# Three normalisations and a weight split moved to GpSimd, and token halves made by column half

**Trace summary.** The page is one execution under the profiler, slowest core; times in us unless marked ns, Lnnn a source line. Parts: engine busy times, 40 slices in busy tenths (PEclk is TensorE's granted clock), DMA queues, the critical chain, the costliest instruction groups (busy, mean ns, idle before and its releaser), DMA issues.

```text
span 383.6 us, 4053 instructions; the slowest of 8 cores (375.3 to 383.6 us)
## 1 busy us (share of the span) xinstructions
PE 266.6 (70%) x1387; PEld 141.0 (37%) x1387; DVE 241.7 (63%) x602; ACT 115.4 (30%) x246; POOL 83.4 (22%) x84
## 2 busy tenths in 40 slices
PE   3889988999999979886608366265662456666850
PEld 3457878895997434643101000010010110001420
DVE  3898996466796751381898454994448954444461
ACT  1739434748869810104211000310001200000020
POOL 0000000000040100251405344144343164434000
PEclk9989998999999969998957755576556575555995
DMA  7999995883989999959999999999999999999920
GB/s 189 329 331 313 336 320 214 232 258 95 296 271 313 282 280 355 298 167 296 335 342 342 339 343 345 343 338 317 338 340 338 342 340 342 349 346 319 339 119 27
DMA packets 22423, 112.75 MB, mean 294 GB/s; under 512 B 2930, under 2 KB 3186, under 8 KB 14082
## 3 DMA queue, kind: packets, MB, share of 16 engines
q0 software_dynamic: 11008, 73.93, 57.6%
q1 hardware_dynamic: 11106, 38.45, 31.8%
q10 hardware_dynamic: 288, 0.11, 0.1%
HBM read 111.70 MB, written 0.26 MB: 292 GB/s over the span
## 4 chain that ended last, share of the span: by engine, by line
DMA 34%; PE 32%; DVE 21%; issue 6%; ACT 3%; POOL 1%; SPq 0%; DVEq 0%
DMA uv<-uv_d,idx 33%; PE ps L409 12%; PE ps L402 5%; PE ps L404 5%; PE ps L403 5%; DVE X L1004 2%; DMA htok<-xs_d 2%; PE ps L438 1%; DVE M L1034 1%; POOL uv L386 1%; DVE wlo L903 1%; PE ps L611 1%; PE ps L539 1%; DVE diag L1234 1%; DVE X L1032 1%
## 5 line engine op out<-in xcount | busy, mean ns | idle before, releaser
L409 PE MATMUL ps<-uv,diag 128*64 128x512 f32 x256 | 99.3, 882 | 83.3 <-DVE diag L1234 82.8
L1227 DVE CUSTOM_DVE_ANT_0 junk<-h1dup,uv 128x1024 f32<-128x1024 f32 x64 | 78.5, 1226 | 66.0 <-DMA uv<-uv_d,idx 65.7
L386 POOL DMA_INDIRECT uv<-uv_d,idx x63 | 73.0, 1159 | 119.3 <-PE ps L409 105.7
L409 PEld LDWEIGHTS ps<-uv,diag 128*64 128x64 f32 x256 | 17.4, 178 | 161.7 <-DVE diag L1234 158.2
L872 ACT ACTIVATE gz<-z 128x1 f32<-128x1 f32 x64 | 13.0, 203 | 148.0 <-DVE z L1227 148.0
L402 PE MATMUL ps<-ht_hi,whi 128*128 128x256 f32 (+1 forms) x128 | 37.8, 295 | 1.5 <-DVE ht_lo L911 1.5
L404 PE MATMUL ps<-ht_hi,wlo 128*128 128x256 f32 (+1 forms) x128 | 37.2, 291 | 0.0
L403 PE MATMUL ps<-ht_lo,whi 128*128 128x256 f32 (+1 forms) x128 | 37.0, 289 | 0.0
L363 POOL DMA_DIRECT2D wo<-wo_d x8 | 4.5, 574 | 108.1 <-PE ps L404 108.1
L402 PEld LDWEIGHTS ps<-ht_hi,whi 128*128 128x128 f32 x128 | 24.9, 194 | 4.8 <-issue 2.4
L403 PEld LDWEIGHTS ps<-ht_lo,whi 128*128 128x128 f32 x128 | 24.9, 195 | 0.0
(11 more groups left out here) (177 smaller groups left out, 370.5 us busy)
## 6 DMA issues: line engine op xcount, KB each, us to landing
ring<-wgl_d SPq DMA_DIRECT2D x16, 512.0 KB, 18.9
ring<-wq_d SPq DMA_DIRECT2D x16, 512.0 KB, 21.2
ring<-wrnn_d SPq DMA_DIRECT2D x12, 512.0 KB, 14.7
ring<-wgr_d SPq DMA_DIRECT2D x8, 512.0 KB, 15.0
ring<-wpa_d SPq DMA_DIRECT2D x8, 512.0 KB, 8.8
wo<-wo_d POOLq DMA_DIRECT2D x8, 512.0 KB, 11.2
ring<-wxp_d SPq DMA_DIRECT2D x4, 512.0 KB, 15.4
ring<-wpb_d SPq DMA_DIRECT2D x4, 512.0 KB, 5.5
```

The lines of the kernel that those rows point to most:

```text
L386: G.indirect_dma_start(uv[:, j % BUFS, :], None, uv_d, bass.IndirectOffsetOnAxis(ap=idx[:, j:j + 1], axis=0))\
L409: last = mm(ps[half * OWN:(half + 1) * OWN, bank, :], stationary, tile[:, half * HD:(half + 1) * HD], start=start, stop=stop)
L1227: V.tensor_tensor_reduce(junk[:, :], h1dup[:, :], uv[:, j % BUFS, 0:D], 1.0, 0.0, ALU.mult, ALU.add, z[:, j:j + 1]).then_inc(z_ready, 1)
```

**Old kernel.**

| what | value |
|---|---|
| time, median of 3 runs | 386.01 us (385.15 to 393.26) |
| the profiled execution's own time | 385.45 us |
| its span on the slowest core | 383.6 us |
| spans of the 8 cores | 375.3 to 383.6 us |
| PE, DVE, ACT, POOL busy | 70%, 63%, 30%, 22% |
| DMA, mean | 294 GB/s |

**Computes.**

```python
h = layer_norm(concat([meta, x]), ln_in_g, ln_in_b)              # 16 + 512 rows of 1024
proj = h @ w_in                                                  # xr, gate_r, xp, g_logits
y_a = rglru_branch(xr, gate_r, ...) @ w_proj_a                   # conv, gates, scan over time
y_b = pool_branch(xp, pool_w, pool_scale) @ w_proj_b
g = sigmoid(g_logits)
h = layer_norm(ALPHA * h + (g[..., :D] * y_a + g[..., D:] * y_b) @ w_out, ln1_g, ln1_b)
ids, wts = peer_retrieve(h, w_q, sub_keys)                       # 8 heads x 16 experts a token
ffn = sum_e wts_e * gelu(expert_u[e] . h) * expert_v[e]          # rows gathered by id
return layer_norm(ALPHA * h + ffn, ln2_g, ln2_b)[:, 16:]
```

**Change tried.** GpSimd subtracts the mean and multiplies by the reciprocal deviation for tiles 0, 1 and 2 (VectorE still makes the statistics and the reciprocal), and makes both halves of the first recurrent weight tile. The tiles' halves are split in the order of SPLIT_ORDER, chunks 0 to 3 of tiles 1 and 2 ahead of chunks 4 to 7, and the first x unit begins when the first two are there. The first recurrent weight moves from third to first in the stream. TensorE transposes three tiles in a row, multiplies gr tiles 0 to 2, makes twelve more warming transposes of the identity, and then multiplies gr tile 3.

```diff
-SPLIT_ORDER = (1, 2, 0, 3, 4)
+SPLIT_ORDER = ((1, 0), (2, 0), (1, 1), (2, 1), (0, 0), (0, 1), (3, 0), (3, 1), (4, 0), (4, 1))
-WARM = (16, 8, 16, 3, 8)
+WARM = (16, 8, 16, 3, 8, 12)
-STREAM = ([("gr", 0), ("gr", 1), ("rnn", 0), ("gr", 2), ("rnn", 1)] + [("gr", k) for k in range(3, C)]
+STREAM = ([("rnn", 0), ("gr", 0), ("gr", 1), ("gr", 2), ("rnn", 1)] + [("gr", k) for k in range(3, C)]
...
@@ gpsimd
+            for t in range(3):
+                rows, row = TILES[t][1], tile_rows(t)
+                pool.wait_ge(rstd_ready, t + 1)
+                G.tensor_scalar(row, row, mv[0:rows, t, 0:1], rstd[0:rows, t:t + 1], ALU.subtract, ALU.mult)\
+                    .then_inc(h_ready, 1)
+
+            raw = ring[:, ring_slot(("rnn", 0)), :]
+            pool.wait_ge(*ring_full(("rnn", 0)))
+            G.tensor_scalar(whi[:, 0, :], raw, 1.0, 0.0, ALU.mult, ALU.add).then_inc(first_hi, 1)
+            pool.wait_ge(first_hi, 1)
+            G.tensor_tensor(wlo[:, 0, :], raw, whi[:, 0, :].bitcast(F32), ALU.subtract).then_inc(first_split, 1)
...
@@ tensor
             keep_warm(WARM[0], X_BANK[0])
             row_transposes(OWN_TILE)
             row_transposes(1)
+            row_transposes(2)
             pe.wait_ge(rows_act, OWN_TILE + 1)
             pe.wait_ge(rows_dve, OWN_TILE + 1)
-            own_product("gr", range(2), GR_BANK, own_rows, C)
-            row_transposes(2)
-            own_product("gr", range(2, 4), GR_BANK, own_rows, C)
-            pe.wait_ge(ht_split, 3)
+            own_product("gr", range(3), GR_BANK, own_rows, C)
+            keep_warm(WARM[5], X_BANK[0])
+            own_product("gr", range(3, 4), GR_BANK, own_rows, C)
+            pe.wait_ge(ht_split, 2)
             x_unit(0, 0)
...
@@ scalar
             deviation(OWN_TILE)
             deviation(1)
+            deviation(2)
             transposed(OWN_TILE)
             transposed(1)
-            deviation(2)
-            rows_high(1, (0,))
-            weight_high(0)
-            rows_high(1, (1,))
             transposed(2)
-            rows_high(2)
+            for b in range(2):
+                for t in (1, 2):
+                    rows_high(t, (b,))
             rows_high(OWN_TILE)
             weight_high(1)
...
@@ vector
-            row_stats(OWN_TILE)
-            row_stats(1)
-            row_norm(OWN_TILE)
-            row_norm(1)
+            for t in (OWN_TILE, 1, 2):
+                row_stats(t)
+                row_rstd(t)
             dve.wait_ge(par_in, 16)
-            transposed(OWN_TILE)
-            row_stats(2)
-            row_norm(2)
-            transposed(1)
-            transposed(2)
-            rows_low(1)
-            weight_low(0)
-            rows_low(2)
+            for t in (OWN_TILE, 1, 2):
+                transposed(t)
+            for b in range(2):
+                for t in (1, 2):
+                    rows_low(t, (b,))
             rows_low(OWN_TILE)
             weight_low(1)
```

More of the change, by code:

```diff
@@ L260, in layer @@
         used = sem("used")
+        first_hi, first_split = sem("first_hi"), sem("first_split")
         rnn_hi, rnn_split = sem("rnn_hi"), sem("rnn_split")
+        rstd_ready = sem("rstd_ready")
         dve_step, act_step = sem("dve_step"), sem("act_step")
@@ L305, in multiplied, with rnn_is_split @@
             return used, max(CONSUMED[name] for name in STREAM if name[0] == kind)
+        def rnn_is_split(m):
+            return (rnn_split, m) if m else (first_split, 1)
         def rnn_multiplied(m):
@@ L334, in stream @@
                         last = STREAM[i - RING]
-                        sp.wait_ge(rnn_split if last[0] == "rnn" else used, CONSUMED[last])
+                        sp.wait_ge(*(rnn_is_split(last[1]) if last[0] == "rnn" else (used, CONSUMED[last])))
                     sp.dma_start(ring[:, i % RING, :], source(name)).then_inc(ring_in[i % RING], 16)
@@ L463, in x_unit @@
                 u, m = X_AT[(c, half)], RNN_AT[("x", c)]
-                pe.wait_ge(rnn_split, m + 1)
+                pe.wait_ge(*rnn_is_split(m))
                 if u >= 2:
@@ L655, in transposed @@
                 if t >= 3:
-                    act.wait_ge(ht_split, 2 * (SPLIT_ORDER.index(t - 2) + 1))
+                    act.wait_ge(ht_split, SPLIT_ORDER.index((t - 2, 1)) + 1)
                 act.wait_ge(tr_done, 2 * t + 1)
@@ L891, in row_stats, with row_rstd @@
                 V.tensor_scalar(veps[0:rows, t:t + 1], mv[0:rows, t, 1:2], EPS, None, ALU.add).then_inc(var_ready, 1)
+            def row_rstd(t):
+                rows = TILES[t][1]
+                dve.wait_ge(sd_ready, t + 1)
+                V.reciprocal(rstd[0:rows, t:t + 1], sdev[0:rows, t:t + 1]).then_inc(rstd_ready, 1)
             def row_norm(t):
                 rows, row = TILES[t][1], tile_rows(t)
-                dve.wait_ge(sd_ready, t + 1)
-                ch.done(V.reciprocal(rstd[0:rows, t:t + 1], sdev[0:rows, t:t + 1]))
-                ch.wait()
+                row_rstd(t)
+                dve.wait_ge(rstd_ready, t + 1)
                 V.tensor_scalar(row, row, mv[0:rows, t, 0:1], rstd[0:rows, t:t + 1], ALU.subtract, ALU.mult)\
@@ L901, in weight_low, with rows_low @@
             def weight_low(m):
-                dve.wait_ge(rnn_hi, m + 1)
+                dve.wait_ge(rnn_hi, m)
                 V.tensor_tensor(wlo[:, m % 2, :], ring[:, ring_slot(("rnn", m)), :], whi[:, m % 2, :].bitcast(F32),
                                 ALU.subtract).then_inc(rnn_split, 1)
-            def rows_low(t):
+            def rows_low(t, parts=range(2)):
                 row, rows = TILES[t]
-                for b in range(2):
-                    dve.wait_ge(ht_hi_done, 2 * SPLIT_ORDER.index(t) + b + 1)
+                for b in parts:
+                    dve.wait_ge(ht_hi_done, SPLIT_ORDER.index((t, b)) + 1)
                     chunks = slice(b * C // 2, (b + 1) * C // 2)
```

**After the run.** Run time went up by 0.78%.

| what | before | after |
|---|---|---|
| median of 6 runs each | 386.68 us | 389.53 us |
| mean of the runs compared | 386.42 us (5) | 389.42 us (6) |
| profiled execution, its span | 385.45 us, 383.6 us | 389.63 us, 387.8 us |
| spans of the 8 cores | 375.3 to 383.6 us | 381.3 to 387.8 us |

The ratio of the means is 1.0078, 95% interval 1.0052 to 1.0104: the change costs about 3.0 us. In some executions, of the kernel before too, cores of one die, or of both, show a lower granted clock and end some per cent later: every comparison leaves such dies out, so that of the two kernels with GpSimd's multiply and add (medians 395.11 and 398.40 us, 11 of 12 runs with such a die) and of the kernel with the added forms (all 3) mostly single dies are compared.

What follows compares the result with a forecast made beforehand. The prediction took VectorE to bound the first 22 us. An earlier x unit (1.5 us) plus clock (about 1.5 us), less about 0.8 us for later gr tiles, gave 2.2 us: 386.0 to 383.8 us, range 381 to 387.

Steps and rivals of the forecast that it cites:

- The step that failed: On GpSimd, the five moved operations: each was taken to last one to three times VectorE's durations.
- A second step: First x unit's start: fourth gr tile landing at 19.05 us, then 1.08 us of products, so 20.1 us at best.
- the 1.5 us forecast: At the first x unit: a start at 20.1 us at best in place of 21.62 us, 1.5 us gained.
- The slower way that it named: GpSimd at four times VectorE's durations: weight halves end near 26.7 us, first x unit 5 us later, time 391 us.
- the time would stay within 2%: Whole kernel: a time within 2% of before, given a chance of 0.94.
- the 2.2 us forecast for the end: Kernel's end: the gain left from the start is passed on, 2.2 us, from 386.0 to 383.8 us.
- The clock term: TensorE, 22 to 34 us, clock 0.86: twelve added warming transposes and a shorter wait may save about 1.5 us more.
- Rivals: First x unit's late start, in the follow-ups: caused by the hand-over to GpSimd or the new order; no chance given.

Runs made afterwards that it cites:

- the kernel with the added forms: The kernel before, with seventeen GpSimd instructions added on an unused buffer, two passes of eight forms; slowest core's span 392.7 to 394.2 us on the dies compared.

**Why the prediction was wrong.**

**The main cause.** The change made the kernel 0.78% slower (389.42 against 386.42 us, means) because the normalisation as GpSimd got it, subtract and then multiply, takes 3.78 us for a tile of 1024 columns where VectorE took 0.81, and three of them in a row stand ahead of TensorE's work in the first 20 us. With the pair of operations alone exchanged for multiply and add, everything else of the change left in place, each took 1.2 us and the first x unit started at 21.2 us instead of 27.3 us (before: 21.9; means of the 8 cores).

**The step that failed** was the price: no row showed such an operation on GpSimd, and the prediction took one to three times VectorE's durations for it. It was 3.78 / 0.81 = 4.7 times. At three times, the third normalisation would have ended near 15.3 us by an estimate from its start at 8.06 us, no later than VectorE's at 15.67; so the prediction's sum had no term for GpSimd's row. It ended at 19.39 us. The bound of one to three times did hold for the two other instructions that moved: the weight's high half took 1.03 us, ScalarE's copy of it 1.04, and the low half 2.35 against VectorE's 1.22. The Trainium skill ("GPSIMD Engine Reference", "3.1 Elementwise — side-by-side cycle accounting") has 1.96 times for a two-input operation; the trace agrees, 1.93 times. The Trainium skill ("GPSIMD Engine Reference", "4.1 Engine selection") has one-input work as "roughly line-rate"; that holds here for multiply and add (1.03 to 1.21 us, but 2.70 us once) and not for subtract and multiply.

**A second step was short.** The prediction set the earliest start of the unit, 20.1 us, by the landing of the fourth gr tile and its 1.08 us of products. The new order put all four gr tiles and the warming behind the third tile's transposes, and no term stood for that. From the third normalisation's end to the unit passed 5.95 us before and 8.22 us after, 2.27 of the 5.99 us of delay on the slowest cores. With multiply and add it was still 7.93 us, so that normalisations 2.46 us earlier gave a unit only 0.5 us earlier on that pair of cores and 0.7 us on the mean, and not the 1.5 us forecast.

**The slower way that it named came near, partly by luck.** It put four times VectorE's durations at 391 us, with the unit 5 us late because both halves of the first weight would end near 26.7 us. The unit was 5.5 us late on the mean, but the halves ended at 22.83 us and nothing waited for them: the transposes and gr tiles behind the third normalisation held the unit.

**What was right.** VectorE was the bound of the first 22 us before, and the change did take work from it (4.73 us busy between 10 and 22 us in place of 10.92); it then waited, behind TensorE's transposes, for GpSimd. That the time would stay within 2% was right too. Whether the 2.2 us forecast for the end would have come with a cheap normalisation is not shown: on single dies the kernel with multiply and add ended at 382.2 us against 383.9 us before, and with the shift made by VectorE, on another chip, at 384.6 against 387.2 us, without a timed result with an interval.

**The clock term was right in size on the core that was read, and half wrong in its cause.** The prediction gave the twelve warming transposes and a shorter wait 1.5 us, by the clock. The unit did go from 4.57 to 3.03 us on the slowest core, but on four of the eight cores it had taken 3.03 to 3.04 us already, so the mean gain is 0.7 us. The idle time ahead of the unit, which the prediction took for the cause, doesn't sort the cores of the kernel before: one with 0.45 us of it ran the unit in 4.51 us, one with 1.75 us in 3.03. With the warming transposes left out the unit still took 3.03 us, directly behind four gr tiles without an idle gap (4.19 us of products in a row), in which the granted clock rose from 0.50 to 1.00. So the transposes were not needed for it, and their 1.46 us on the chain delayed the unit.

**The delay was passed on**, as the prediction had expected of a gain: 4.45 us at the end of the first unit and at the pooling sums, 4.2 us at the end of the slowest core. Over all cores the mean delay was 5.5 us at the unit's start, 3.1 us at the first gather and 4.0 us at the end; what changed it after the unit, beyond its 0.7 us, was not followed further.

**Rivals.** That the hand-over to GpSimd, or the new order by itself, was the main cause is ruled out for the unit's start by multiply and add, which left both in place. Moving the normalisations alone, in the old order, cost more than the change (ratio 1.0255, interval 1.0192 to 1.0319). The order is not free either: with the normalisations back on VectorE and the rest left, the unit started at 24.1 us, 2.2 us later than before, and two runs took 385.38 and 387.74 us against 385.27 to 385.77 us. For the time at the end the price is the best supported cause and not a timed one: on the same chip the dies with multiply and add ended at 381.2 to 382.7 us, those with the slow pair and without warming at 383.3 to 388.3 us.

**What to carry to other kernels.**

An engine for which the profile has no row of the operation in question has no price: a few instructions of the exact form, put where the engine is idle, give it before work is moved. Run each form more than once and read the other engines beside it: here one form took 2.70 and then 1.21 us, and the added forms themselves made the kernel nearly 10 us slower. On GpSimd write the normalisation as multiply by the reciprocal deviation and add minus mean times reciprocal deviation: 1.20 in place of 3.78 us a tile, though a gain of the whole kernel by it is not shown. And when work leaves the bound engine, add up the new engine's row on the same path: three operations at 3.78 us are 11.3 us there, whatever the first one is relieved of. Then see what the new order puts behind that row.

**What the runs showed of the hardware.**

- On GpSimd the pair of operations set the price of a one-input instruction on 128x1024 f32 more than columns or constants did. Subtract and multiply took 3.6 to 4.2 us with two columns or two constants; subtract alone 2.85 us in the first pass and 3.34 us in the second; multiply and add 1.19 to 1.21 us in place with two columns (2.70 to 2.91 us in the first pass of the added forms) and 1.03 us into another buffer with two constants. Subtract and multiply with one column and one constant took 6.8 to 7.9 us in the first pass and 4.7 us in the second; this stays open. 64 partitions cost as much as 128 (3.78 us); half the width cost about half (2.10 us).
- GpSimd's work is not free for VectorE. With the normalisations back on VectorE, one of them met GpSimd's split of the first weight on each of the eight cores, took 1.49 to 2.38 us in place of 0.81, and ended 0.54 to 0.56 us after GpSimd's instruction (on core 7 GpSimd's ended at 15.72 us, the normalisation at 16.26). With the forms added to an otherwise idle GpSimd one pooling operation took 2.27 us in place of 0.69 and ended 0.55 us after GpSimd's two-input operation. But beside GpSimd's subtract and multiply (12.10 to 16.00 us, 16.10 to 19.88 us) a normalisation kept its 0.81 us (from 14.29 us), and two low halves of the rows, with two inputs each, kept their 1.28 us together (from 18.31 us). The Trainium skill ("SBUF — State Buffer", "🔬 SBUF: two separate sides") says that the two share a port pair as an exclusive lock, for VectorE operations in a 2-port mode or with two inputs from SBUF against a GpSimd operation that reads SBUF, and that the later one waits for the whole instruction of the other. The slowed operations fit that, and the low halves beside subtract and multiply do not; no run here separates the port from other causes.
